# A group's second pack step between the halves of its second products, and two PSUM banks for the steps of the last expert that runs on all tokens

**Profiler page.** How to read it: one execution, slowest core, us unless ns; L and a number is a source line. 1 busy time by engine, 2 the same in 40 slices (tenths; PEclk the granted TensorE clock), 3 DMA queues, 4 the chain that set the end, 5 groups by cost and what they waited for, 6 DMA issues and landing times.

```text
span 1562.5 us, 19591 instructions
## 1 busy us (share of the span) xinstructions
PE 1473.9 (94%) x7256; PEld 1139.3 (73%) x7256; DVE 992.6 (64%) x1401; ACT 740.4 (47%) x1017; POOL 141.6 (9%) x137
## 2 busy tenths in 40 slices
PE   6999999999999999999999999899997899999995
PEld 5787777888888787777787878687776687554542
DVE  5787676777787688767777787865556753111114
ACT  4635576454444554476545454444654353223222
POOL 0452000000000057000000000000000000000000
PEclk9999999999999999999999999999998899999998
DMA  7444333567767553433357667633333352799994
GB/s 299 170 142 160 135 135 112 186 245 281 277 236 267 176 184 139 150 125 133 136 188 290 260 244 289 229 137 135 121 108 108 148 189 108 312 421 392 370 381 170
DMA packets 45296, 323.77 MB, mean 207 GB/s; under 512 B 5265, under 2 KB 5393, under 8 KB 6673
## 3 DMA queue, kind: packets, MB, share of 16 engines
q1 hardware_dynamic: 38304, 278.94, 48.2%
q0 software_dynamic: 4608, 33.56, 5.5%
q10 hardware_dynamic: 2290, 10.02, 1.8%
HBM read 321.45 MB, written 1.05 MB: 206 GB/s over the span
## 4 chain that ended last, share of the span: by engine, by line
PE 78%; DVE 9%; ACT 6%; issue 4%; DMA 2%; ACTq 0%; POOL 0%; DVEq 0%; SPq 0%
PE PS L248 75%; PE PS L253 4%; DMA stage<-wexp 2%; DVE w_lo L269 1%; DVE PR L280 1%; ACT S L262 1%; ACT L262 1%; ACT w_hi L262 1%; DVE S L269 1%; DVE a_lo L280 1%; DVE X L269 1%; DVE S L280 1%; DMA cact<-c 1%; ACT PR L262 1%; ACT pack L262 1%
## 5 line engine op out<-in xcount | busy, mean ns | idle before, releaser
L269 DVE TENSOR_TENSOR w_lo<-stage,w_hi 128x1024 fp32r<-128x1024 f32 x370 | 461.8, 1259 | 241.2 <-ACT w_hi L262 240.8
L262 ACT ACTIVATE w_hi<-stage 128x1024 fp32r<-128x1024 f32 x370 | 388.7, 1056 | 472.2 <-PE PS L248 471.8
L248 PE MATMUL PS<-w_hi,a_hi 128*128 128x512 f32 x1040 | 420.4, 404 | 13.9 <-DVE w_lo L269 6.5
L248 PE MATMUL PS<-w_hi,a_lo 128*128 128x512 f32 x1040 | 407.8, 392 | 0.0
L248 PE MATMUL PS<-w_lo,a_hi 128*128 128x512 f32 x1040 | 407.7, 392 | 0.0
L248 PEld LDWEIGHTS PS<-w_hi,a_hi 128*128 128x128 f32 x1040 | 196.5, 189 | 63.5 <-issue 10.4
L248 PEld LDWEIGHTS PS<-w_hi,a_lo 128*128 128x128 f32 x1040 | 196.3, 189 | 42.8
L248 PEld LDWEIGHTS PS<-w_lo,a_hi 128*128 128x128 f32 x1040 | 196.8, 189 | 38.7 <-issue 1.0
L310 POOL TENSOR_TENSOR st<-st,mhalf 128x8 f32<-128x8 f32 (+3 forms) x28 | 30.7, 1095 | 975.5 <-DVE st L276 975.1
L262 ACT ACTIVATE PR<-PS 128x512 f32<-128x512 f32 (+4 forms) x63 | 30.9, 491 | 138.0 <-PE PS L248 127.9
L248 PE MATMUL PS<-w_hi,h_hi 128*128 128x512 f32 (+1 forms) x232 | 94.3, 406 | 1.6 <-issue 1.0
(11 more groups left out here) (249 smaller groups left out, 1841.4 us busy)
## 6 DMA issues: line engine op xcount, KB each, us to landing
stage<-wall SPq DMA_DIRECT2D x170, 1024.0 KB, 4.9
stage<-wexp SPq DMA_DIRECT2D x96, 1024.0 KB, 8.1
PR<-wada POOLq DMA_DIRECT2D x32, 1024.0 KB, 8.3
G<-gate_b ACTq DMA_DIRECT2D x2, 1536.0 KB, 8.7
lsm<-small ACTq DMA_DIRECT2D x3, 563.0 KB, 3.6
X<-x_in ACTq DMA_DIRECT2D x1, 1024.0 KB, 7.6
PR<-rows ACTq DMA_DIRECT2D x1, 1024.0 KB, 4.5
out<-S ACTq DMA_DIRECT2D x2, 512.0 KB, 2.7
```

What stands on the lines that cost most here:

```text
L248: ins = self.e.matmul(out, lhsT, rhs, start=start, stop=stop, skip_group_check=True)
L262: self.tell(self.e.activation(out, in_, func, **kw), sem, chain)
L269: self.tell(self.e.tensor_tensor(out, a, b, op), sem, chain)
```

**Old kernel.**

- time, median of 3 runs (lowest, highest): 1563.13 us (1562.58, 1563.45)
- the profiled execution's own time, and its span: 1564.31 us, 1562.5 us
- TensorE busy (PE): 1473.9 us, 94% of the span
- VectorE busy (DVE): 992.6 us, 64%
- ScalarE busy (ACT): 740.4 us, 47%
- chain that ended last, by engine: PE 78%, DVE 9%, ACT 6%, issue 4%, DMA 2%
- read from HBM: 321.45 MB, 206 GB/s over the span

**Reference program.**

```python
combine = jnp.sum(jax.nn.one_hot(global_idx, N_EXPERTS) * weights[..., None], axis=1)
out = jnp.zeros_like(t)
for e in range(N_EXPERTS):
    hid = jax.nn.silu(t @ w_gate[e]) * (t @ w_up[e])          # 1024 -> 256
    out = out + combine[:, e:e + 1] * (hid @ w_down[e])       # 256 -> 1024
```

**Change tried.**

`step_bank` gives the steps beside expert 4 banks 5 and 7 in turn (13, 15 and 17 bank 5; 14, 16 and 18 bank 7), and each waits for the reading of the last step in its own bank. The first group's second products wait for the reading of both last steps. A group's second step moves, on TensorE, ScalarE and VectorE alike, from behind the two halves of the second products to between them.

```diff
         def step_bank(s):
-            return 7 if s < EARLY else group_bank(STEP_AT[s][0])
+            if s >= EARLY:
+                return group_bank(STEP_AT[s][0])
+            return 5 if STEP_AT[s][0] == WHOLE - 1 and (EARLY - s) % 2 == 0 else 7
+
+        def last_in_bank(s):
+            return s - 1 if s >= EARLY else next((x for x in range(s - 1, -1, -1) if step_bank(x) == step_bank(s)), None)
...
         def steps_pe(p, todo):
...
-                if s:
-                    p.wait_ge(*step_read(s - 1))
+                if last_in_bank(s) is not None:
+                    p.wait_ge(*step_read(last_in_bank(s)))
...
         def down_slots_pe(p, g):
             p.wait_ge("ex_hid", hidden_of(g))
             if g == 0:
+                p.wait_ge(*step_read(EARLY - 2))
                 p.wait_ge(*step_read(EARLY - 1))
...
             for nh in range(2):
+                if nh:
+                    steps_pe(p, group_steps_at(g, 1))
                 p.wait_ge("y_lo", 2 * (g - 1) + nh + 1)
...
         def experts_pe(p):
                 steps_pe(p, group_steps_at(g, 0))
                 down_slots_pe(p, g)
-                steps_pe(p, group_steps_at(g, 1))
...
         def experts_act(a):
                 for nh, bank in enumerate(Y_BANKS):
+                    if nh:
+                        steps_act(a, group_steps_at(g, 1))
                     a.wait_ge("y_done", 2 * g + nh + 1)
                     a.act(y_hi[rows, nh * W:(nh + 1) * W], PS[rows, bank, :], ..., sem="y_hi")
-                steps_act(a, group_steps_at(g, 1))
...
         def experts_dve(v):
                 for nh, bank in enumerate(Y_BANKS):
                     cols = slice(nh * W, (nh + 1) * W)
+                    if nh:
+                        steps_dve(v, group_steps_at(g, 1))
                     v.wait_ge("y_hi", 2 * g + nh + 1)
                     v.stt(y_lo[rows, cols], PS[rows, bank, :], ..., sem="y_lo")
-                steps_dve(v, group_steps_at(g, 1))
```

**Effect.** The edit saved 1.0% of the run time.

The kernel after the change takes 1547.24 us (median of 6 runs, 1545.76 to 1554.75), the kernel before 1563.29 us (median of 6, 1562.58 to 1570.98): 16.05 us less. The ratio is 0.9897, with a 95% interval of 0.9879 to 0.9915.

The account below looks back on a forecast made before the run. TensorE was taken to set the pace from 1310 us on, held up by waits behind pack steps. 3.9 + 2 + 7.2 - 2 = 11.1 us saved gave 1552.0 us, with 1547.0 to 1557.0 us in 8 of 10 cases.

Parts of the forecast that it names:

- The predicted mechanism: TensorE sets the pace from 1310 us on; 12.7 us of its waits, nearly all behind pack steps, can mostly go.
- Waits beside the last expert: Steps beside the last expert on all tokens: two banks remove the waits between steps but for 0.4 us, saving 3.9 us.
- The clock: TensorE at 0.50 of full speed from 1318.9 to about 1325 us: without gaps it may stay up, saving 2 us.
- The groups: Nine waits behind a group's second step, 8.4 us: half of the second products covers the reading, saving 7.2 us.
- Handed back to the transfers: Light groups at the end eat weights faster than they come, so 2 us of TensorE's gain is lost again.
- the other forecast: From the first group on transfers alone set the end; only the first part's gain stays, about 1558 us.
- The way to slower: Block sums wait for the later-read second half, 1 us in each of nine groups, clock falling: 1567 us; chance slower 0.02.

**Why the prediction was right, and where its terms were off.**

**The main cause.** TensorE sets the pace from the last all-token expert on, and it stood still behind pack steps because the next work needed the bank that ScalarE or VectorE was still reading. The change takes all thirteen such waits away. With the two banks alone the kernel took 8.5 us less, with the second steps between the halves alone 7.4 us less, and with both 16.05 us less: within the noise of some 3 us the parts add. The predicted mechanism holds; the predicted 11.1 us was 5 us short, and 1547.24 us lies just inside the range of 1547.0 to 1557.0 us, at its lower edge. In the two profiled executions the difference is 17.5 us: against the forecast, 1.0 us more from the waits beside the last expert, 2.05 from the clock, 0.15 from the groups, 1.5 that was not handed back, and 1.6 in the tail, which no term of the forecast stood for.

**Waits beside the last expert: 3.9 us forecast, 4.9 us measured.** The stretch from the first step beside the last all-token expert to the first group's second products became 8.95 us shorter. Of these, 4.05 went when the gaps were only filled with unread matmuls; the other 4.9 are the price of standing still. The forecast summed the idle times of the profile, some 1.07 us each (4.3 us), and left 0.4 of them. Across such a gap the starts of two matmuls lay 1.35 us apart, where neighbours without a gap lie 0.12 us apart, so one gap cost 1.23 us, and four cost 4.9 (timeline of TensorE, before):

```profile
1315.14 0.28 PE L248 MATMUL PS<-onehot,xs_hi 128*128 128x256 f32 x1
1315.26 0.28 PE L248 MATMUL PS<-onehot,xs_lo 128*128 128x256 f32 x1
1316.61 0.39 PE L248 MATMUL PS<-onehot,xs_hi 128*128 128x256 f32 x1 [1.07 <-ACT pack L262]
```

**The clock: 2 us forecast, about 4 us measured.** This is the term that was off most: "for that I count 2 us, an estimate, of the 4 that those stretches lost". Half was left out, and no row asked for that. TensorE's granted clock fell to 0.50, its 1.2 GHz level, from 1318.9 us to about 1325 us, and again for some 3 us from 1335.7 us (0.66 in the mean of 1335 to 1340 us). In the kernel with the gaps filled, and in the one with the halves and the gaps filled, it stayed at 1.00 (2.4 GHz) and the stretch took 25.36 and 25.34 us instead of 29.41. In all, the two traces with the gaps left in (before, halves alone) show the fall at the same place, and the four without them (after, two banks alone, the two filled ones) don't. These are single executions, but the others point the same way: the mean granted clock of a whole execution was 0.980 on average before (29 executions) and with the halves alone (12), and 0.982 to 0.984 in the four kernels without those gaps (6 to 12 each). It also varied from one execution to the next (0.975 to 0.988 before), so the 4 us are not the same in each. The Trainium skill, in "TensorE: Matmul & The Clock Gate", section "A second HAM failure mode: psum-queue depth-cycling", tells of short idles between groups of matmuls that go round PSUM banks, frequent enough for the clock to swing between its two levels. These traces agree as to the short idles, 1.07 us between steps of about 1 us; here, though, the matmuls are float32 and the steps stayed in one bank, where the page's kernel was bf16 and went round several.

**The groups: 7.2 us forecast, 7.35 us measured.** The nine waits of 8.4 us in all are gone, and the half of the second products that now stands between the step and the next first products covers the reading even in pairs of 32 columns, where it is only 1.0 us. Splitting the products has a small price of its own: in the first such pair the time from the step ahead of the products to the next first products fell by 0.27 us (5.58 to 5.31), though a wait of 0.63 us went; in the group behind it, whose wait was 1.07 us, the time from the second products to the next first products fell by 1.15 us (5.62 to 4.47).

**Handed back to the transfers: 2 us forecast, 0.5 us measured.** The transfers did run at 421 GB/s with all queues busy, as forecast. But before the change they were not saturated all the way: from 1425 to 1445 us they moved 364 GB/s, from 1425 to 1505 us 372 in the mean, and SyncE, which issues the transfers, waited for TensorE to free places in SBUF (161.0 us in all from 1300 to 1540 us, 145.1 after). When TensorE freed them sooner they ran at 421 GB/s from 1425 to 1445 us, and at 399 in the mean to 1505 us. The last wait for weights grew from 2.2 to 2.7 us only; with the halves alone it was 2.1 us, so what the groups gained was not handed back, and the other forecast, that the transfers alone set the end and the time stays at about 1558 us, falls. With the halves moved and the gaps filled the wait was 3.3 us, so a further gain may in part show up there; how much reserve the transfers still have, no run shows.

**The way to slower** (1567 us) was that reading the second half behind the pack copies would make the block sums wait. No such wait exists in the groups after: the only ones of TensorE from 1250 us on are 2.7 us for weights and 1.7 us in the tail, which was there before too.

**What stays open.** The tails of the profiled executions differ by the clock: the last pair's 16 products took 3.45 us before, 2.85 with the halves alone and 3.01 with the halves moved and the gaps filled, but 1.85 to 1.86 after, with the two banks alone and with the gaps alone filled. The wait for weights just ahead of them doesn't tell the two kinds apart: 2.2, 2.1 and 3.3 us against 2.7, 2.5 and 1.0. That is 1.6 of the 17.5 us between the spans, and what decides it was not tried. Nor is it known how often the clock falls behind the gaps in the groups (see the last section).

**What to carry to other kernels.**

Where the pacing engine waits for another to read one bank, either give the writer a second bank or put work that the reading doesn't touch between the writer and its next user; half of a product that is due anyway will do. The Trainium skill says in "Perfetto Trace Analysis", section "Optimization Strategy", that the same gap repeated on the engine that should be saturated can mean too few buffers. Of the thirteen gaps of 0.6 to 1.1 us here, the four beside the last expert went with a second bank, the nine in the groups with another order of work and no further bank. Price such a gap by the distance between starts (here 1.23 us for 1.07 us of idle time), and where a low clock stands behind a series of them, count the whole of what it costs. To learn that share beforehand, fill the gaps with unread matmuls and look again.

**What the runs showed of the hardware that was not expected.**

Two idle gaps of 1.07 us, each behind about 1 us of matmuls, were enough in the kernel before: the first matmul behind the second gap ran at the lower clock already (0.58 us at 1318.90 us, where the first matmul behind the first gap took 0.39). It came back to full speed about 6 us later, with a second spell of 3 us at 1335.7 us. The nine gaps in the groups, of 0.6 to 1.1 us each but 10 us or more apart, had no such effect in the kernel before, nor with the two banks alone: the granted clock is 1.00 in each window from 1345 to 1525 us of either. But gaps that far apart are not safe. In the kernel with only the gaps beside the last expert filled, which keeps the same nine, the clock fell once: 0.66 in the mean of 1440 to 1445 us, behind a gap of 1.06 us at 1439.5 us and 13.7 us after the one before it, and the 16 products there took 5.35 us instead of 3.65. So the nine waits may at times cost clock as well as idle time; one execution is too little to show it.
